# Only used rows gathered and scattered in an expert stage, and smaller tiles in another order in a delta rule

### Which function is being tuned?

```python
def hier_moe(x, w_group, b_group, w_expert, b_expert, w1, w3, w2):
    ...                                    # each of T = 1024 tokens picks 2 of 32 experts
    A = T * TOP_K_INNER                    # 2048 pairs
    padded = (counts + MOE_BLOCK - 1) // MOE_BLOCK * MOE_BLOCK
    ...
    row_tok = jnp.zeros((n_rows,), jnp.int32).at[dest].set(tok[order])
    xs = xf[row_tok].reshape(n_blk, MOE_BLOCK, D_)

    def expert_block(args):
        xb, e = args
        hid = jax.nn.silu(xb @ w1[e]) * (xb @ w3[e])
        return hid @ w2[e]

    ys = lax.map(expert_block, (xs, blk_exp)).reshape(n_rows, D_)
    out = jax.ops.segment_sum(ys * row_gate[:, None], row_tok, num_segments=T)
```

### What does the change do?

The routing marks unused rows with token number 2,048 instead of 0. In the second expert stage the gather leaves out rows whose token number is over 1,023, and the store becomes a scatter that leaves out rows whose number is beyond the table; the gather buffer and the whole result table are cleared beforehand. In the delta rule the second level joins pairs of blocks by 32 by 32 products, the third by 64 by 64 products, the copies of the third level take the corners alone, and VectorE's and TensorE's work stands in another order.

```diff
 def delta_rule(...):
+        def pairs(d, q):
+            if q == LV - 1:
+                return [(near(d), far(d))]
+            quarter = [slice(i * P // 4, (i + 1) * P // 4) for i in range(4)]
+            return [(quarter[i], quarter[i + 1]) if d == 0 else (quarter[i + 1], quarter[i]) for i in (0, 2)]
+        def corner(ap, rows, cols):
+            return ap[:, :].rearrange("p (h m) -> p h m", m=P)[rows, :, cols]
...
+                def tiles(bank, lhs, rhs, spots, done):
+                    for h in range(H2):
+                        for at, left, right in spots:
+                            last = pe.matmul(head(bank, h)[at[0], at[1]], lhs(h)[left[0], left[1]], rhs(h)[right[0], right[1]], start=True, stop=True)
+                    last.then_inc(done, 1)
...
-                        product(bank_i[d], t(d, "N", i, 3), t(d, "T0" if q == 0 else "T"), U_ready[d])
+                        if q == 0:
+                            product(bank_i[d], t(d, "N", i, 3), t(d, "T0"), U_ready[d])
+                        else:
+                            tiles(bank_i[d], t(d, "N", i, 3), t(d, "T"), [((b, a), (a, b), (a, a)) for a, b in pairs(d, q)], U_ready[d])
...
-                        product(bank_i[d], t(d, "U"), t(d, "Tt", i), TET_ready[d])
+                            product(bank_i[d], t(d, "U"), t(d, "Tt", i), TET_ready[d])
+                        else:
+                            tiles(bank_i[d], t(d, "U"), t(d, "Tt", i), [((a, b), (b, a), (b, b)) for a, b in pairs(d, q)], TET_ready[d])
...
                     U(i, 1)
+                    TET(i, 1)
                     key_query(m)
-                    TET(i, 1)
                     turn_T(i, 2)
...
-                        dve.copy_predicated(heads(W[d]["Tt"][i % 2]), alike(mask[:, d, q, :]).bitcast(I32), heads(bank_i[d])).then_inc(Tt_done[d], 1)
+                        if q == LV - 1:
+                            dve.tensor_copy(corner(W[d]["Tt"][i % 2], near(d), far(d)), corner(bank_i[d], near(d), far(d))).then_inc(Tt_done[d], 1)
+                        else:
+                            dve.copy_predicated(heads(W[d]["Tt"][i % 2]), alike(mask[:, d, q, :]).bitcast(I32), heads(bank_i[d])).then_inc(Tt_done[d], 1)
...
+                    right_side(n)
                     coupling(m)
-                    right_side(n)
                     solve_start(s)
-                    solve(s, (15, 14, 13))
+                    solve(s, (15, 14, 13, 12))
                     merge(i, 0)
-                    solve(s, (12, 11, 10))
+                    solve(s, (11, 10, 9))
                     queries(i)
-                    solve(s, (9, 8, 7))
                     state(n)
-                    solve(s, (6, 5, 4, 3, 2, 1))
+                    solve(s, (8, 7, 6, 5, 4))
+                    merge(i, 1)
+                    attention(m)
+                    solve(s, (3, 2, 1))
                     solve_end(s)
-                    attention(m)
-                    merge(i, 1)
                     merge(i, 2)
...
+                            act.copy(corner(W[d]["T"], near(d), near(d)), corner(bank_i[d], near(d), near(d))).then_inc(T_copied[d], 1)
...
+                            act.copy(corner(W[d]["U"], far(d), near(d)), corner(bank_i[d], far(d), near(d))).then_inc(U_copied[d], 1)
...
+NO_TOKEN = 2 * SEQ
 def experts(...):
+                if extra is not None:
+                    pool.memset(xe[:, :, :], 0.0)
...
+                def skip(n):
+                    return {} if extra is None else {"bounds_check": n - 1, "oob_is_err": False}
...
                     pool.indirect_dma_start(out=xe[:, par, :], out_offset=None, in_=x_n,
-                                            in_offset=bass.IndirectOffsetOnAxis(ap=ib[:, par:par + 1], axis=0)).then_inc(xe_in[par], 16)
+                                            in_offset=bass.IndirectOffsetOnAxis(ap=ib[:, par:par + 1], axis=0), **skip(SEQ)).then_inc(xe_in[par], 16)
...
+                    if row_no is not None:
+                        pool.tensor_copy(ob[:, par:par + 1], row_all[:, bass.ds(b, 1)])
+                        pool.drain()
...
-                        pool.dma_start(rows_out[bass.ds(b * P, P), :], y[:, par, :]).then_inc(stored, 16)
+                        pool.indirect_dma_start(out=rows_out, out_offset=bass.IndirectOffsetOnAxis(ap=ob[:, par:par + 1], axis=0),
+                                                in_=y[:, par, :], in_offset=None, **skip(total * P)).then_inc(stored, 16)
...
+                    dve.tensor_scalar(unused[:, :], ib_all[:, 0:total], float(SEQ), float(2 * total * P), ALU.is_ge, ALU.mult)
+                    dve.drain()
+                    dve.tensor_tensor(row_all[:, :], unused[:, :], row_base[:, :], ALU.add)
...
-                pool.memset(zrow[:, :], 0).then_inc(zeroed, 1)
+                pool.memset(zrow[:, :], NO_TOKEN).then_inc(zeroed, 1)
...
-                       [s["images"].rearrange("i (p a) c -> (i p) (a c)", a=2), s["moe1"], s["rows2"][N_EXP2 * P:]])
+                       [s["images"].rearrange("i (p a) c -> (i p) (a c)", a=2), s["moe1"], s["rows2"]])
```

More of the change, by code:

```diff
@@ L362, in delta_rule @@
     SIDES = 2 * UB
+    HALF = P // 2
     with Phase(nc, name) as ph:
-        mask = ph.sb("mask", [P, 2, LV, P])
+        mask = ph.sb("mask", [P, 2, LV - 1, P])
         raw = ph.sb("raw", [P, NT, 2 * DH])
@@ L457, in alike, with near, far @@
             return ap.rearrange("p (h m) -> p h m", h=1).to_broadcast([P, H2, P])
+        def near(d):
+            return slice(0, HALF) if d == 0 else slice(HALF, P)
+        def far(d):
+            return slice(HALF, P) if d == 0 else slice(0, HALF)
+        def pairs(d, q):
[5 more added lines that the diff above has]
+            return ap[:, :].rearrange("p (h m) -> p h m", m=P)[rows, :, cols]
         def side(ap, d):
@@ L469, in _ @@
                 for d in range(2):
-                    sp.dma_start(mask[:, d].rearrange("p l m -> p (l m)"), masks[d][:, LOW * P:(LOW + LV) * P]).then_inc(ins_in, 16)
+                    sp.dma_start(mask[:, d].rearrange("p l m -> p (l m)"), masks[d][:, LOW * P:(LOW + LV - 1) * P]).then_inc(ins_in, 16)
                 sp.dma_start(raw[:, :, :], gv.rearrange("(t p) c -> p t c", p=P)).then_inc(ins_in, 16)
@@ L957, in copy_T @@
                         act.wait_ge(T_ready[d], i * (LV - 1) + q)
-                        copy(d, "T", bank_i[d], T_copied)
+                        if q == LV - 1:
+                            act.copy(corner(W[d]["T"], near(d), near(d)), corner(bank_i[d], near(d), near(d))).then_inc(T_copied[d], 1)
+                        else:
+                            copy(d, "T", bank_i[d], T_copied)
                 def copy_U(i, q):
@@ L964, in copy_U @@
                         act.wait_ge(U_ready[d], i * LV + q + 1)
-                        copy(d, "U", bank_i[d], U_copied)
+                        if q == LV - 1:
+                            act.copy(corner(W[d]["U"], far(d), near(d)), corner(bank_i[d], far(d), near(d))).then_inc(U_copied[d], 1)
+                        else:
+                            copy(d, "U", bank_i[d], U_copied)
                 def copy_u(n):
@@ L1023, with experts @@
 NT2 = SEQ // P
-def experts(nc, name, k, blocks, tok_of, x_n, w_gate, w_up, w_down, gates=None, acc=None, rows_out=None, extra=None):
+NO_TOKEN = 2 * SEQ
+def experts(nc, name, k, blocks, tok_of, x_n, w_gate, w_up, w_down, gates=None, acc=None, rows_out=None, extra=None, row_no=None):
     more_blocks, expert_of, used = (0, None, None) if extra is None else extra
@@ L1067, in experts @@
         tab = ph.sb("tab", [1, 64], I32)
+        row_base = ph.sb("row_base", [P, total])
+        unused = ph.sb("unused", [P, total])
+        row_all = ph.sb("row_all", [P, total], U32)
         up_ps = [ph.ps(f"up{i}", [P, 2, BANK]) for i in range(FH)]
@@ L1072, in experts @@
         tab_in = ph.sem("tab_in")
+        rows_made = ph.sem("rows_made")
         w_in = [ph.sem(f"w_in{i}") for i in range(R)]
@@ L1093, in over_extra @@
         def over_extra(eng, body):
-            eng.wait_ge(tab_in, 32)
+            eng.wait_ge(tab_in, 48)
             count = eng.value_load(tab[0:1, 62:63], min_val=0, max_val=more_blocks)
@@ L1127, in _ @@
                 sp.dma_start(ib_all[:, 0:total], tok_of.rearrange("b p -> p b"), allow_slow_non_contiguous=True).then_inc(idx_in, 16)
+                if row_no is not None:
+                    sp.dma_start(row_base[:, :], row_no).then_inc(tab_in, 16)
                 if gates is not None:
@@ L1213, in _ @@
                 if extra is not None:
-                    pool.memset(ib_all[:, total:total + 1], 0)
+                    pool.memset(ib_all[:, total:total + 1], NO_TOKEN)
                     pool.drain()
                 gather(0, 0)
+                if row_no is not None:
+                    pool.wait_ge(rows_made, 1)
                 prepare_store(0, 0)
@@ L1448, in _ @@
                 dve.sem_inc(y_dve, 2)
+                if row_no is not None:
```

(10 more changed lines are left out.)

### What did one profiled run look like?

How to read it: one execution, slowest core, us unless ns; L and a number is a source line. 1 busy time by engine, 2 the same in 40 slices (tenths; PEclk the granted TensorE clock), 3 DMA queues, 4 the chain that set the end, 5 groups by cost and what they waited for, 6 DMA issues and landing times. The chain is left out here.

```text
span 4408.0 us, 51781 instructions
## 1 busy us (share of the span) xinstructions
PE 3621.0 (82%) x18146; PEld 2901.7 (66%) x18146; DVE 2642.3 (60%) x3034; ACT 1978.5 (45%) x2427; POOL 788.5 (18%) x679
## 2 busy tenths in 40 slices
PE   5999799478677599995899998885789748999982
PEld 3877566477654488884777776464577637777771
DVE  3264377366556699896444332788433338888875
ACT  2153055344321477774222231573444216777762
POOL 0010300233220022222100000232342011111113
PEclk7999999689887799997999998597899869999996
DMA  5254430544245799997422222242421819999995
GB/s 204 69 206 164 165 121 11 139 126 134 96 150 199 258 387 396 391 397 264 130 79 70 85 73 78 74 146 98 139 68 42 181 56 366 392 392 392 392 345 202
DMA packets 448484, 846.06 MB, mean 192 GB/s; under 512 B 90855, under 2 KB 196519, under 8 KB 442155
## 3 DMA queue, kind: packets, MB, share of 16 engines
q1 hardware_dynamic: 409374, 733.76, 47.4%
q0 software_dynamic: 26704, 92.08, 6.0%
q10 hardware_dynamic: 12224, 17.83, 1.1%
HBM read 702.15 MB, written 136.70 MB: 190 GB/s over the span
## 5 line engine op out<-in xcount | busy, mean ns | idle before, releaser
L1453 DVE TENSOR_TENSOR exp_w_rest<-exp_raw,exp_w_top 128x2048 fp32r<-128x2048 f32 x402 | 912.5, 2289 | 189.2 <-ACT exp_w_top L1359 187.1
L1359 ACT CAST exp_w_top<-exp_raw 128x2048 fp32r<-128x2048 f32 x402 | 768.2, 1916 | 260.8 <-DMA exp_raw<-in_moe_w 107.3
L1260 PE MATMUL exp_up<-exp_w_top,exp_xt_top 128*128 128x512 f32 x1072 | 426.3, 398 | 8.4 <-DVE exp_xt_rest L1458 5.5
L1262 PE MATMUL exp_up<-exp_w_top,exp_xt_rest 128*128 128x512 f32 x1072 | 423.0, 395 | 0.0
L1261 PE MATMUL exp_up<-exp_w_rest,exp_xt_top 128*128 128x512 f32 x1072 | 421.9, 394 | 0.0
L3693 PE MATMUL proj_acc<-proj_h_top,proj_w_top 128*128 128x512 f32 (+1 forms) x848 | 331.5, 391 | 14.0 <-DVE proj_h_rest L3586 8.2
L3695 PE MATMUL proj_acc<-proj_h_top,proj_w_rest 128*128 128x512 f32 (+1 forms) x848 | 320.8, 378 | 0.0
L3694 PE MATMUL proj_acc<-proj_h_rest,proj_w_top 128*128 128x512 f32 (+1 forms) x848 | 320.8, 378 | 0.0
L1260 PEld LDWEIGHTS exp_up<-exp_w_top,exp_xt_top 128*128 128x128 f32 x1072 | 204.5, 191 | 53.0 <-issue 10.5
L1262 PEld LDWEIGHTS exp_up<-exp_w_top,exp_xt_rest 128*128 128x128 f32 x1072 | 203.8, 190 | 44.9
L1261 PEld LDWEIGHTS exp_up<-exp_w_rest,exp_xt_top 128*128 128x128 f32 x1072 | 204.5, 191 | 43.6
(11 more groups left out here) (583 smaller groups left out, 8280.0 us busy)
## 6 DMA issues: line engine op xcount, KB each, us to landing
exp_raw<-in_moe_w SPq DMA_DIRECT2D x210, 1024.0 KB, 13.4
exp_raw<-in_w_gate SPq DMA_DIRECT2D x64, 1024.0 KB, 11.7
exp_raw<-in_w_up SPq DMA_DIRECT2D x64, 1024.0 KB, 10.7
exp_raw<-in_w_down SPq DMA_DIRECT2D x64, 1024.0 KB, 11.4
proj_raw<-in_w_in SPq DMA_DIRECT2D x39, 1024.0 KB, 5.3
proj_raw<-in_w_mod SPq DMA_DIRECT2D x24, 1024.0 KB, 4.9
scratch_rows<-exp_y POOLq DMA_DIRECT2D x35, 512.0 KB
gdn_x<-scratch_g_t SPq DMA_DIRECT2D x16, 768.0 KB, 7.9
```

What stands on the lines that cost most here:

```text
L1260: pe.matmul(out, l_top, w_top[s][:, cs], start=(kk == 0), stop=False)
L1262: last = pe.matmul(out, l_rest, w_top[s][:, cs], start=False, stop=(kk == n_k - 1))
L1359: act.copy(w_top[slot(at, u, Q)][:, :], raw[slot(at, u, R)][:, :]).then_inc(top_done, 1)
L1453: dve.tensor_tensor(w_rest[s][:, :], raw[slot(at, u, R)][:, :], w_top[s][:, :].bitcast(F32), ALU.subtract).then_inc(rest_done, 1)
```

### How long did it take before?

| | |
|---|---|
| time, median of three runs | 4414.98 us (4413.22 to 4415.23) |
| profiled execution: time, span | 4409.68 us, 4408.0 us |
| TensorE busy, share of the span | 3621.0 us, 82% |
| VectorE busy | 2642.3 us, 60% |
| ScalarE busy | 1978.5 us, 45% |
| GpSimd busy | 788.5 us, 18% |
| moved by transfers | 846.06 MB, mean 192 GB/s |
| delta rule, 840 to 1190 us: transfers, mean granted clock | 110 GB/s, 0.89 |
| second expert stage, 3700 to 4200 us: transfers, mean granted clock | 392 GB/s, 1.00 |

### What was expected?

The prediction took the transfer engines, at 392 GB/s, to bound the second expert stage; about 42 us saved there and 0 us net in the delta rule gave 4415 - 42 = 4373 us, range 4350 to 4398.

### What happened to the run time?

Faster: a run takes 0.71% less time than it did.

The changed kernel takes 4379.03 us (median of 6 runs) against 4412.7 us (6 runs): ratio 0.9929, interval 0.9916 to 0.9941, or 33.7 us less.

The account below looks back on a forecast made before the run.

Parts of the forecast that it names:

- The transfers bound the expert stage before: Second expert stage: transfers limit it, 7.34 MB a block at 392 GB/s is 18.7 us, the measured time.
- A skipped row costs no transfer: Expert stage store: leaving out unused rows removes 0.57 MB and, if skipped rows cost no transfer, 1.45 us a block.
- The rival of the prediction: Expert stage: skipped rows keep transfer slots, 18.75 us a block stays, some 10 us added, 4425 us; slower: 0.04.
- 17.5 us a block in the expert stage: Second expert stage: a block falls from 18.75 us to 17.5 instead of 17.3, with VectorE's floor close.
- VectorE, at 16.6 us, is the next floor of the expert stage: Expert stage: after the transfers VectorE limits next, its load being 0.88 of 18.75 or 16.6 us a block.
- A gain times 35 blocks: Second expert stage: 1.2 us saved on each of 35 blocks, about 42 us.
- 0 us net in the delta rule: Delta rule: small tiles' savings become waiting for the reloaded image; 0 us net, within 8 either way.
- Clearing 32 more blocks hides behind the attention stage: Attention stage: clearing 32 more blocks hides behind its compute.

Follow-up runs that it names:

- the same kernel without rows: The changed kernel with gather and scatter of the second expert stage leaving out all rows but number 0; one run, 4367.41 us.
- the expert part alone: The changed kernel (routing table, gather, scatter, clearing) with the delta rule of before: 4393.24 us against 4408.4 us, ratio 0.9967.
- the delta rule alone: The kernel before with the changed delta rule (small tiles, new order), routing and experts as before: 4398.65 us against 4412.55 us, ratio 0.9965.

### Why the prediction held in its total and missed in its parts

The forecast was 4373 us, faster, within 4350 to 4398; measured were 4379.03 us. It put 42 us into the expert stage and nothing into the delta rule. In the profiles the expert stage gives 16.5 us and the delta rule 7.4; over five profiles with the new delta rule and three with the old, that stretch averages 399.2 against 410.4 us, 11 us less. Two errors in opposite directions partly cancelled, so that the total came close is in part luck. Another 5.2 us of the difference between the two profiles lie ahead of the attention stage, where nothing was changed; over all eight profiles that point lies between 496.9 and 505.7 us, with the changed kernel at one end and the same kernel without rows at the other, so this is scatter.

- **Main cause of the measured outcome.** Rows without a token no longer move in the second expert stage, which the transfers limit, and in the delta rule smaller products in a new order take 13.0 us from TensorE's busy time (227.4 to 214.4 us from the second to the tenth end of the solve) while its idle time there does not shrink (61.5 and 64.5 us). With the expert part alone the kernel took 4393.24 us against 4408.4 us (ratio 0.9967), with the delta rule alone 4398.65 against 4412.55 us (0.9965); multiplied that is 0.9932, and both together measured 0.9929.
- **The transfers bound the expert stage before: right.** With a third of TensorE's products there left out, the kernel before kept 392 GB/s and took 18.6 us a block against 18.75 us.
- **A skipped row costs no transfer: nearly right.** With gather and scatter leaving out all rows but number 0, the 6,480 packets of GpSimd's queue, nearly all small, took 0.9% of 16 engines in 400 us, some 9 ns each (0.009 x 6400 us / 6480). The rival of the prediction, that skipped rows keep their transfer slots and the stage stays at 18.75 us, is out: it took 18.05 us.
- **17.5 us a block in the expert stage: mis-sized, 18.05 in the 400 us from 3800.** The step that failed took the 392 GB/s as fixed and divided fewer bytes by it. The rate fell to 374 GB/s: 564 weight packets took over 200 ns, where none took over 98 before, and their 299 us are 4.7% of the engines' time. It was not TensorE: with a third of its products left out, busy 159.53 of 200 us, the changed stage still took in 133 MiB of weights in 400 us, the same number as with all products. The used rows of an expert fill a block from partition 0 on, 58.5 on average; when they were spread over all 128 partitions in that lighter kernel, the rate rose from 372 to 384 GB/s, the pace fell to 17.65 us, and such packets took 104 us instead of 294. So part of the saved bytes was lost because the rest lay unevenly. Why engines stand still meanwhile is argued, not shown: SyncE issues a weight unit only when VectorE has split the one six units earlier, so an engine that has finished its part of those may have nothing to take up. The Trainium skill, "DMA: Bandwidth & Descriptors", section "The descriptor swizzle", has transfer engines 0 to 7 write partitions 0 to 63 and 8 to 15 the others in a 128-partition transfer that GpSimd issues; the rise with spreading agrees, though the trace does not number the engines. By that map, taken for gather and scatter alike, and as an estimate from that page and this case's bytes, an engine of the first half carries up to 0.393 MB of weights and 0.060 MB of rows, 0.453 MB, hardly less than 0.459 MB before; the measured gain lies between this and an even share of 0.423 MB.
- **VectorE, at 16.6 us, is the next floor of the expert stage: wrong.** TensorE was nearer. It was busy 191.99 of 200 us before, which is 18.0 of 18.75 us, and with no rows moving it ran at 17.8 us a block, busy 200 of 200 us. So at an unchanged transfer rate the gain would have ended near there, above the 17.5 us forecast.
- **A gain times 35 blocks: mis-sized, 25.** The first four steps already ran at 17.85 us before, and 17.81 after; the three further blocks run one after another and took 82.0 and then 83.3 us. The 25 in between went from 18.76 to 18.13 us, 15.7 us together.
- **0 us net in the delta rule, as what the small tiles save turns into waiting for the reloaded image: mis-sized, about 11 us.** The waiting came, but not in full. In one turn of either profile the solve's end moved 1.7 us later after the first merge (2 forecast); over the stage, waiting for the reloaded image grew from 0.6 to 13.2 us. But the image's path had more to spare than 2 us: its load was taken as 4 us from issue to use, and 2.7 us were measured (964.28 to 967.02); the same loads already took 2.9 us to land before, the median of 20, which leaves 3.8 us to spare. The path from the solve's end to the first product shrank from 14.1 to 10.8 us, so a turn gained 3.3 and lost 1.7: 34.8 us instead of 36.4. From the second to the tenth end of the solve it is 1.25 us a turn (288.9 to 278.9 us). With the changed delta rule alone the kernel took 13.9 us less, with an interval of 7 to 24, so a gain of 7 us is not ruled out. What the small tiles and the order give apart from each other was not tried.
- **Clearing 32 more blocks hides behind the attention stage: right.** From that stage's first load to the delta rule's load of `gdn_raw` it took 276.9 us before and 277.1 after.

### What carries over to other kernels?

When bytes are taken out of a stage that transfers limit, ask where the remaining bytes lie: rows packed into the first partitions can lower the rate of everything else, and spreading them is a change of index alone. Take the next floor from the busiest engine's row, and count only the blocks that wait for the limit today. Where two engines stand within 2% of each other, a busy share of 99% does not tell which one limits: take work away from one and look at the pace. The transfers' share does not tell it either: it was 1.04 where they held the pace and 1.02 where TensorE did.

### What did the runs show of the hardware that was not expected?

An indirect transfer with a bound leaves a small packet of some 9 ns for each skipped row: with nearly all rows skipped, 6,480 packets moved 0.03 MB in 400 us. The sum of all transfers fell from 392 to 374 GB/s although fewer bytes were asked for, and rose from 372 to 384 GB/s when the same rows stood in other partitions, in a kernel with less work for TensorE. TensorE was busy 198.88 of 200 us in a stage whose pace stayed at 18.05 us a block when a third of its products was taken away. The transfers' busy share counts packets that are held up: it was 1.02, at 354 GB/s, in the stage without rows, where TensorE was busy 200 of 200 us and 1,281 weight packets took over 200 ns.
